# First norm by token tiles, final norm with the store, and neighbourhood attention with its projections spread over its units

## The edit

The first norm and the turning of h to features are one stage, `stage_norm_features`, pipelined over token tiles: ScalarE applies mean and deviation, VectorE one multiplication and one addition with combined rows, TensorE turns the tile, ScalarE copies it from PSUM. The residual's own multiplication and addition with ln1_g and ln1_b are done by VectorE in the route stage. In attention v is made once for all four pairs of heads with 512 output columns, over all eight PSUM banks; q and k of the next pair are made three matmuls at a time, twice in each of the 16 units of the current pair; the loops over the pairs are written out. The final norm sums its squares by tokens on ScalarE after the transposition and multiplies straight from PSUM in the store's pipeline. The diff is cut to added lines and their context; what they replace is in the functions above.

```diff
+def stage_norm_features(nc, I, v, nmean, ss, factor, shift, g, b, h_dram, h2T, ident):
+
+
+    NB = 4
+    with Stage(nc, "ln1") as s:
+        gain, off = s.sb("gain", [P, D]), s.sb("offset", [P, D])
+        rstd, mr = s.sb("rstd", [P, TT]), s.sb("mean_rstd", [P, TT])
+        h2 = s.sb("h2", [P, NB, D])
+        turned = s.ps("turned", [P, NB, KT, P])
...
+                sp.wait_ge(h_done, t + 1)
+                sp.dma_start(view[t], h2[:, t % NB]).then_inc(stored[t % NB], 16)
...
         def _(act):
+            def leave(t):
+                act.wait_ge(ready, t + 1)
+                act.copy(h2T[:, :, t * P:(t + 1) * P], turned[:, t % NB]).then_inc(took, 1)
+
             act.wait_ge(var_ready, 1)
             act.activation(rstd[:], rstd[:], ACT.Sqrt).then_inc(root, 1)
+            act.wait_ge(mr_ready, 1)
+            for t in range(TT):
+                act.activation(v[:, t], v[:, t], ACT.Identity, bias=mr[:, t:t + 1], scale=rstd[:, t:t + 1]).then_inc(norm, 1)
+                if t >= 2:
+                    leave(t - 2)
+            leave(TT - 2)
+            leave(TT - 1)
 
         @block.vector
         def _(dve):
             dve.tensor_scalar(rstd[:], ss[:], 1.0 / D, LN_EPS, ALU.mult, ALU.add).then_inc(var_ready, 1)
             dve.wait_ge(root, 1)
+            dve.reciprocal(rstd[:], rstd[:]).then_inc(r_set, 1)
+            dve.wait_ge(r_set, 1)
+            dve.tensor_tensor(mr[:], nmean[:], rstd[:], ALU.mult).then_inc(mr_ready, 1)
             dve.wait_ge(par, 32)
+            dve.scalar_tensor_tensor(out=gain[:], in0=factor, scalar=1.0, in1=g, op0=ALU.add, op1=ALU.mult).then_inc(rows_set, 1)
+            dve.scalar_tensor_tensor(out=off[:], in0=factor, scalar=1.0, in1=b, op0=ALU.add, op1=ALU.mult).then_inc(off_part, 1)
+            dve.wait_ge(off_part, 1)
+            dve.tensor_tensor(off[:], off[:], shift, ALU.add).then_inc(rows_set, 1)
+
+            def scale(t):
+                dve.wait_ge(norm, t + 1)
+                if t >= NB:
+                    dve.wait_ge(ready, t - NB + 1)
+                    dve.wait_ge(stored[t % NB], 16 * (t // NB))
+                dve.tensor_tensor(h2[:, t % NB], v[:, t], gain[:], ALU.mult).then_inc(scaled, 1)
+
+            dve.wait_ge(rows_set, 2)
+            scale(0)
             for t in range(TT):
+                if t + 1 < TT:
+                    scale(t + 1)
+                dve.wait_ge(scaled, t + 1)
+                dve.tensor_tensor(h2[:, t % NB], h2[:, t % NB], off[:], ALU.add).then_inc(h_done, 1)
+
+        @block.tensor
+        def _(pe):
+            for t in range(TT):
+                pe.wait_ge(h_done, t + 1)
+                if t >= NB:
+                    pe.wait_ge(took, t - NB + 1)
+                rows = h2[:, t % NB].rearrange("p (c k) -> p k c", k=KT)
+                for k in range(KT):
+                    mm = pe.transpose(turned[:, t % NB, k], rows[:, k], ident)
+                mm.then_inc(ready, 1)
...
+            for t in range(TT):
+                dve.tensor_tensor(v[:, t], v[:, t], g[:], ALU.mult).then_inc(v_scaled, 1)
+            for t in range(TT):
+                dve.wait_ge(v_scaled, t + 1)
+                dve.tensor_tensor(v[:, t], v[:, t], b[:], ALU.add).then_inc(v_done, 1)
+            dve.wait_ge(v_done, TT)
...
+def stage_final(nc, hT, gain, ident, out):
+
+    with Stage(nc, "final") as s:
+        o, junk = s.sb("o", [P, 4, D]), s.sb("junk", [P, 2, D])
+        g = s.sb("gain", [P, D])
+        ss, r = s.sb("ss", [P, TT]), s.sb("r", [P, TT])
         turned = s.ps("turned", [P, 4, D])
+        par, ready, ss_ready, var_ready, root, r_ready, o_ready = (s.sem(n) for n in (
...
         @block.tensor
         def _(pe):
             for t in range(TT):
                 if t >= 4:
+                    pe.wait_ge(o_ready, t - 3)
                 for k in range(KT):
+                    mm = pe.transpose(turned[:, t % 4, k * P:(k + 1) * P], hT[:, k, t * P:(t + 1) * P], ident)
                 mm.then_inc(ready, 1)
 
         @block.scalar
         def _(act):
+            def deviation(t):
+                act.wait_ge(var_ready, t + 1)
+                act.activation(r[:, t:t + 1], r[:, t:t + 1], ACT.Sqrt).then_inc(root, 1)
+
+            for t in range(TT):
+                act.wait_ge(ready, t + 1)
+                if t >= 2:
+                    act.wait_ge(ss_ready, t - 1)
+                act.activation(junk[:, t % 2], turned[:, t % 4], ACT.Square, accum_out=ss[:, t:t + 1]).then_inc(ss_ready, 1)
+                if t:
+                    deviation(t - 1)
+            deviation(TT - 1)
 
         @block.vector
         def _(dve):
...
+            dve.wait_ge(par, 16)
+            variance(0)
             for t in range(TT):
+                if t + 1 < TT:
+                    variance(t + 1)
+                dve.wait_ge(root, t + 1)
+                dve.reciprocal(r[:, t:t + 1], r[:, t:t + 1]).then_inc(r_ready, 1)
+                dve.wait_ge(r_ready, t + 1)
+                if t >= 4:
+                    dve.wait_ge(stored[t % 4], 16 * (t // 4))
+                dve.scalar_tensor_tensor(out=o[:, t % 4], in0=turned[:, t % 4], scalar=r[:, t:t + 1], in1=g[:],
+                                         op0=ALU.mult, op1=ALU.mult).then_inc(o_ready, 1)
...
+    HP = 4
+    UNITS = HP * U
+    HALF = KT * P
...
+        (w, wl), wh = s.both("w", [P, 2, 2 * HALF]), s.sb("w_high", [P, 2, 2 * HALF], F32R)
         mask = s.sb("mask", [P, SLOTS, GRID])
+        tb = s.sb("bias", [P, 2, 2, SLOTS, GRID])
+        qT, kT, V = s.sb("qT", [P, 2, SEQ]), s.sb("kT", [P, 2, SEQ]), s.sb("V", [P, TT, NW])
...
+        S, T, O, F = s.ps("S", [P, 3 * NW]), s.ps("T", [P, SEQ]), s.ps("O", [P, NW]), s.ps("F", [P, 2, NW])
...
+            for k in range(KT):
+                sp.dma_start(v_part(w, k), win[:, k, 2 * NW:3 * NW]).then_inc(v_in[k], 16)
...
+            for k in range(KT):
+                pool.wait_ge(v_in[k], 16)
+                pool.tensor_copy(v_part(wh, k), v_part(w, k)).then_inc(m["w_high"], 1)
+                pool.wait_ge(m["w_high"], k + 1)
+                pool.tensor_tensor(v_part(wl, k), v_part(w, k), v_part(wh, k), ALU.subtract).then_inc(m["w_ready"], 1)
+            for i in range(HP):
+                pool.wait_ge(w_in[i % 2], 32 * (i // 2 + 1))
+                for n, c in enumerate((1, 0)):
+                    pool.tensor_copy(part(wh, i, c), part(w, i, c)).then_inc(m["w_high"], 1)
+                    pool.wait_ge(m["w_high"], KT + 2 * i + n + 1)
+                    pool.tensor_tensor(part(wl, i, c), part(w, i, c), part(wh, i, c), ALU.subtract).then_inc(m["w_ready"], 1)
...
+            bank = [F[:, 0], F[:, 1], S[:, 0:NW], S[:, NW:2 * NW], S[:, 2 * NW:], T[:, 0:NW], T[:, NW:], O[:]]
+            for k in range(KT):
+                pe.wait_ge(m["w_ready"], k + 1)
+                for t in range(TT):
+                    rows = slice(t * P, (t + 1) * P)
+                    pe.matmul(bank[t], uh[:, k, rows], v_part(wh, k), start=(k == 0), stop=False)
+                    pe.matmul(bank[t], uh[:, k, rows], v_part(wl, k), start=False, stop=False)
+                    mm = pe.matmul(bank[t], ul[:, k, rows], v_part(wh, k), start=False, stop=(k == KT - 1))
+                if k % 4 == 3:
+                    mm.then_inc(m["v_used"], 1)
+            pe.wait_ge(m["v_used"], 2)
+            pe.sem_inc(m["v_ps"], 1)
+
+            def projections(i):
+                for n, (c, half) in enumerate(((1, 0), (0, 0), (0, 1), (1, 1))):
+                    cols = slice(half * NW, half * NW + NW)
...
                     for k in range(KT):
+                        at = slice(k * P, (k + 1) * P)
                         for a, b in ((wh, uh), (wh, ul), (wl, uh)):
+                            mm = pe.matmul(F[:, n % 2], part(a, i, c)[:, at], b[:, k, cols], start=(k == 0 and a is wh and b is uh),
+                                           stop=(k == KT - 1 and a is wl))
+                        if k == KT - 1:
+                            mm.then_inc(m["f_ps"], 1)
+                        yield
+
+            def scores(g):
+                i, u = g // U, g % U
+                p, hh, row, n, slot = window(g)
...
+                if g >= 2:
+                    pe.wait_ge(m["m_set"], g - 1)
+                q, k0 = qT[:, hh, p * P:(p + 1) * P], row * GRID
+                main = k0 + (GRID if hh and n > NW else 0)
+                mm = pe.matmul(scores_of(hh, NW), q, kT[:, i % 2, main:main + NW], start=True, stop=True)
+                if n > NW:
+
+                    pe.wait_ge(m["m_set"], g)
+                    at, tail = (NW, k0 + NW) if hh == 0 else (2 * NW - GRID, k0)
+                    mm = pe.matmul(S[:, at:at + GRID], q, kT[:, i % 2, tail:tail + GRID], start=True, stop=True)
+                mm.then_inc(m["s_ps"], 1)
+
+            def turn_out(pp):
+                pe.wait_ge(m["y_sb"], 2 * pp + 2)
+                pe.transpose(T[:, 768:768 + P], yt[:, pp % 2], ident).then_inc(m["yT_ps"], 1)
+
```

(175 more changed lines are left out.)

256 lines of the change are left out of this document (72 added, 184 removed).

## What the kernel has to compute

```python
# first block, between the mixer and the experts
x = layer_norm(DEEPNORM_ALPHA * x + (1.0 + gt1) * y, ln1_g[l], ln1_b[l])
h = x * (1.0 + sc2) + sh2
y = hierarchical_moe(h, ...)          # routed from h; x is the residual
...
# second block, 8 heads of 64 on a grid of 16 x 64 tokens, window 8 x 16
z = rms_norm_2(h, mix_norm[i]) @ w_in[i]
q, k, v, s_in, gates = jnp.split(z, splits, axis=-1)
sc = jnp.einsum('bchd,brcwhd->bhcrw', qr, kn) * scale + bias[None]
pr = jax.nn.softmax(sc, axis=-1)
out = jnp.einsum('bhcrw,brcwhd->bchd', pr, vn)
...
# the last step
return rms_norm_2(h, final_norm)
```

## Baseline

| what | value |
| --- | --- |
| time, median of 3 executions | 4690.48 us (4690.40 to 4694.99) |
| the profiled execution: its time / its span | 4696.06 us / 4694.3 us |
| busy in the span: PE / DVE / ACT / POOL | 3804.4 / 1504.4 / 799.8 / 892.7 us |
| first norm: its first VectorE instruction starts | 988.58 us |
| last matrix of the next stage (h by features) copied, VectorE | starts 1059.79 us |
| route: its first VectorE instruction starts | 1067.13 us |
| attention: first memset, start | 2887.03 us |
| attention: first weights converted on GpSimd, from landing | 2898.68 to 2908.15 us |
| attention: first score matmul, start | 2956.8 us |
| attention: last TensorE instruction (start) and first of the next stage | 3302.31 and 3320.32 us |

### Its profile

The page is one execution under the profiler, slowest core; times in us unless marked ns, Lnnn a source line. Parts: engine busy times, 40 slices in busy tenths (PEclk is TensorE's granted clock), DMA queues, the critical chain, the costliest instruction groups (busy, mean ns, idle before and its releaser), DMA issues. The chain is left out here.

```text
span 4694.3 us, 44174 instructions
## 1 busy us (share of the span) xinstructions
PE 3804.4 (81%) x16964; PEld 2824.0 (60%) x16964; DVE 1504.4 (32%) x2443; ACT 799.8 (17%) x1184; POOL 892.7 (19%) x543
## 2 busy tenths in 40 slices
PE   5968888744999499999923665999897999999976
PEld 3536777534444388877721443777564788877754
DVE  1124555662111431112257662233101231111244
ACT  0123333310111400001110111232101100001121
POOL 0002222011110233223302002010122323223310
PEclk7988999865999799999966887999998999999988
DMA  5015000411999411112111001110211211112111
GB/s 184 23 22 233 10 10 1 163 66 35 346 364 364 164 46 54 45 36 85 45 54 32 15 11 41 26 39 12 54 40 58 81 54 45 45 45 76 45 42 53
DMA packets 356736, 371.26 MB, mean 79 GB/s; under 512 B 66278, under 2 KB 294901, under 8 KB 356086
## 3 DMA queue, kind: packets, MB, share of 16 engines
q1 hardware_dynamic: 341160, 312.85, 21.2%
q0 software_dynamic: 9792, 35.55, 2.1%
q10 hardware_dynamic: 5648, 20.97, 1.1%
HBM read 302.02 MB, written 64.95 MB: 78 GB/s over the span
## 5 line engine op out<-in xcount | busy, mean ns | idle before, releaser
L2179 PE MATMUL ffn_in_acc<-uT_halves,ffn_in_w_high 128*128 128x512 f32 x1344 | 523.7, 390 | 0.0
L2180 PE MATMUL ffn_in_acc<-hT_halves,ffn_in_w_high 128*128 128x512 f32 x1344 | 522.9, 389 | 0.0
L2124 PE MATMUL ffn_in_acc<-uT_halves,ffn_in_w_halves 128*128 128x512 f32 x1408 | 429.0, 389 | 0.0
L2325 PE MATMUL ffn_out_acc<-uT_halves,ffn_out_w_high 128*128 128x512 f32 x704 | 279.1, 396 | 43.9 <-POOL ffn_out_w_halves L2280 29.3
L2124 PEld LDWEIGHTS ffn_in_acc<-uT_halves,ffn_in_w_halves 128*128 128x128 f32 x1408 | 264.3, 188 | 55.0
L2217 DVE TENSOR_TENSOR ffn_in_scaled<-ffn_in_acc,ffn_in_rms 128x1024 f32<-128x1024 f32 x44 | 53.9, 1225 | 729.6 <-PE ffn_in_acc L2124 729.5
L2180 PEld LDWEIGHTS ffn_in_acc<-hT_halves,ffn_in_w_high 128*128 128x128 f32 x1344 | 252.3, 188 | 52.8 <-issue 0.5
L2179 PEld LDWEIGHTS ffn_in_acc<-uT_halves,ffn_in_w_high 128*128 128x128 f32 x1344 | 252.3, 188 | 52.7 <-issue 0.5
L2326 PE MATMUL ffn_out_acc<-uT_halves,ffn_out_w_high 128*128 128x512 f32 x704 | 277.9, 395 | 0.0
L1565 PE MATMUL moe_gu<-moe_w_gate_up,moe_xT 128*128 128x512 f32 x512 | 227.6, 598 | 2.3 <-ACT moe_xT L1608 2.3
L2329 PE MATMUL ffn_out_acc<-uT_halves,ffn_out_w_halves 128*128 128x512 f32 x704 | 220.3, 394 | 0.0
(11 more groups left out here) (648 smaller groups left out, 6885.3 us busy)
## 6 DMA issues: line engine op xcount, KB each, us to landing
moe_w_gate_up<-in_moe_w_gate_dram SPq DMA_DIRECT2D x32, 1024.0 KB, 7.9
moe_w_gate_up<-in_moe_w_up_dram SPq DMA_DIRECT2D x32, 1024.0 KB, 12.6
moe_w_down<-in_moe_w_down_dram SPq DMA_DIRECT2D x32, 1024.0 KB, 11.1
y_rows<-squares SPq DMA_DIRECT2D x6, 4096.0 KB, 33.7
ffn_in_w<-in_ffn_w_gate_dram SPq DMA_DIRECT2D x44, 512.0 KB, 4.2
ffn_in_w<-in_ffn_w_up_dram SPq DMA_DIRECT2D x44, 512.0 KB, 5.4
ffn_out_w<-in_ffn_w_down_dram SPq DMA_DIRECT2D x44, 512.0 KB
y_rows<-moe_y ACTq DMA_DIRECT2D x32, 512.0 KB, 7.7
```

The lines of the kernel that those rows point to most:

```text
L2124: mm = pe.matmul(acc[:, j, q, cols], ww[:, j, k], src[:, kk, cols], start=first, stop=last)
L2179: pe.matmul(acc[:, j, q, cols], wh[:, j, k], high[:, kk, cols], start=(kk == 0), stop=False)
L2180: pe.matmul(acc[:, j, q, cols], wh[:, j, k], low[:, kk, cols], start=False, stop=False)
L2325: pe.matmul(acc[:, q, cols], wh[:, j, f, o], ah[j][:, f, cols], start=first and f == 0, stop=False, skip_group_check=True)
```

## Forecast, written ahead of the run

The prediction put all three places on one path of stages behind barriers, with TensorE bounding attention's units. Savings of 70, 38 and 26 us made 134, a little taken off for stalls: 4560 us, range 4535 to 4598.

## On the chip

Change in run time: -3.5%.

The kernel takes 4531.55 us (median of 4 executions, 4527.24 to 4532.70) where the kernel before took 4692.73 us (4690.40 to 4696.80). The ratio is 0.9654, with a 95% interval of 0.9637 to 0.9671: 161 us or 3.5% less.

What follows compares the result with a forecast made beforehand.

Steps and rivals of the forecast that it cites:

- V once with 512 columns: Attention: v made once takes 44 us instead of about 90, saving 46; TensorE also starts about 15 us earlier.
- The passages: Attention, between pairs: stops of about 3 us fall away three times; filled idle time gives some 6 us more.
- masks and key copies: Attention, inside the units: a cost of about 6 us set against the savings.
- TensorE bounds the units: Attention, first pair: TensorE is busy 46.7 of the units' 52.3 us, so it sets their time.
- interleaving hides little: Attention units: inserted q and k matmuls only fill TensorE's few idle microseconds.
- First norm: Norm ahead of route, 78 us before: two passes per tile, 20 us, plus 9 ahead and 4 behind; some 38 less.
- The slow multiplication: First norm: VectorE's multiplication takes 3.24 us beside GpSimd and 1.23 otherwise.
- The residual's 18.3 us of passes: Route stage: 16 passes, forecast at 20 us, fit into the 27.3 us VectorE waits for the logits.
- The end: Final norm and store, 52 us before: 5 to start, 16 for tiles, 5 for the last store; about 26 less.
- The sum: Whole kernel: attention, first norm and end together save 134 us, with a little taken off.
- the allowance for unseen stalls: Whole kernel: a little taken off the 134 us for stalls not seen; no separate size given.
- The feared case: Attention: all 64 units take 6.5 us, not 3.1 to 4.5; about 165 us more, end at 4725; slower given 0.02.

## Afterwards

### Why the prediction was right in direction and too small

The main cause of the 161 us is attention, with 96.6 of the 164.3 us between the profiled spans; with the old attention put back alone the kernel took 4631.75 us, 100 us more. It has two parts: v made once, and the passages between the pairs of heads.

**V once with 512 columns: right in its sum, with its largest term 6 us too high.** The forecast took 46 us off some 90 us of work on v, and a start 15 us earlier, 61 us together. With only v changed in the old attention, attention shrank from 447.4 to 386.3 us, 61.1 us. But the work on v had been four times 21.5 us, as the stretch of 23 us that the forecast read for it also held matmuls of k and copies; it is 46.2 us now, 40 us less. The start is 16.2 us earlier (19.1 instead of 35.3 us from the stage ahead). The other 5 us are what is left, after small losses elsewhere, of 6 us in the three passages: from the last unit to the first they shrank from 54.8, 55.4 and 55.4 us to 31.1, 32.7 and 31.1, more than by the 21.5 us of v, as v is no longer copied there and the clock fell less often. That these 5 us make up for the term read too high is luck. The cause of the 40 us is the width: with 128 columns a float32r matmul took 0.111 us at 2.4 GHz, with 512 columns 0.227, and when v was made once by narrow matmuls at the full clock, the kernel took 38.7 us more. The Trainium skill says in "TensorE: Matmul & The Clock Gate", section "Back-to-back issue gap", that the spacing of a stream of matmuls is set by the weight load and the matmul together, with about 81 ns at 128 and 131 ns at 512 columns. The trace agrees in kind, that narrow matmuls pay for their weight loads (busy in 74.00 of 74.00 us); its numbers, 111 and 227 ns for float32r, are the ones that hold here.

**The passages: this step failed.** The forecast said "the stops between pairs fall away, about 3 us three times. Idle time filled gives some 6 us. Against this stand masks and key copies inside the units, about 6 us": 9 us in all. The runs showed 35.6 us beyond v made once. The forecast had priced a stop by the one wait that the profile names, for the copies of q, k and v, and only at the three inner passages. In the kernel before, a passage cost some 9.4 us beyond its matmuls and one unit, and the wait was 3.2 us of it. From the attention in which only v is changed to the new one there are three steps. The first, 24.8 us, came with q and k copied in halves under running matmuls and the last output of a pair turned within the next pair's first units. By the traces 7.4 us of it are the copies at the three passages and 4.3 us the turn. Another 7.4 us lie ahead of the first unit: TensorE had waited 2.7 us for v (0.9 after the step) and 2.1 us for q and k there, and had run at a clock of 0.57 for 4.0 us. The other 5.6 us are clock, slightly shorter units and the end. These parts are read from traces, and no run changes one of them alone. The second step, keeping the chain of units running into the next pair, gave 8.3 us. The third, spreading q and k over the units, gave 2.5 us. The masks and key copies, priced at 6 us, cost nothing that can be seen: in the middle units the distance from unit to unit grew from 3.30 and 3.19 us to 4.70 and 4.59, with and without a mask in them, and six matmuls of 0.227 us make 1.36.

That TensorE bounds the units and that interleaving hides little was right: with q and k made in one piece, the units running on, the kernel lost 4.2 us. But interleaving and doing away with the stop are two things, and the second was worth far more.

**First norm: near in its sum, by luck.** Forecast 38 us less, measured 34.9 from its first instruction to the first one of the route stage (78.6 to 43.7 us). But the forecast's terms, 9 us ahead, 20 of passes and 4 behind, make 33 us, and so 45 us less and not 38; that 38 came near is luck. Measured were 9.0, 24.4 and 10.3 us. The last term was taken too small: behind the last pass VectorE stands still for 10.3 us, up to the landing of route's tables. The passes take 3.3 us per tile in the middle and not 2.5, as VectorE waits 1.98 us in every second tile for ScalarE: that engine has the next tile's normalisation queued behind the copy of a turned tile, and so waits for TensorE first. The slow multiplication was priced by the right cause: before, it took 3.24 us in the seven tiles in which GpSimd worked beside it and 1.23 us in the first, where GpSimd had not begun; now it takes 1.23 us in all tiles, and GpSimd has no part. The Trainium skill says in "GPSIMD Engine Reference", section "1. Specifications", that GpSimd shares its SBUF interfaces with VectorE and contends with VectorE instructions of two SBUF inputs; the trace agrees, as this multiplication has two. The residual's 18.3 us of passes fit under the logits, with 9.05 us to spare.

**The end: right in kind, 3 us too small.** Forecast 26 us less with 2 us per tile; measured 29.1 us. Its three terms were 5 us to start, 16 for the tiles and 5 for the last store; measured were 7.6, 11.4 and 3.6 us. A tile takes 1.45 us and not 2, of which 1.28 is VectorE's product.

**The sum.** 70 + 38 + 26 = 134 us was forecast, and some taken off. Measured between the profiled spans were 96.6 us, 35.8 (the norm with the start of route), 29.1 and 2.8 elsewhere. The 27 us too little in attention are nearly the whole error; the allowance for unseen stalls made it larger. The feared case, units of 6.5 us by a longer chain or by code loading, did not come: the middle units took 4.7 us, and TensorE was busy in 70.10 of 70.10 us.

### What to carry to other kernels

Price a boundary between two rounds of a pipeline by the distance from the last ordinary unit of one round to the first of the next, less the work in between, and not by the one wait that the profile names: it also holds the running out, the refilling, and what the clock loses. Here that was 9.4 us, and the named wait 3.2. If a product is made again in each round with few columns, make it once with 512: at 0.111 against 0.227 us for a fourth of the columns it cost twice the time here. And look at a boundary before spreading work over units that TensorE already fills: spreading gave 2.5 us of attention, while the two steps before it (copies hidden under matmuls and the last output turned later, then the chain kept running) gave 33.

### What the runs showed of the hardware

TensorE's clock did not rise under a stream of float32r matmuls with 128 columns that began at 1.2 GHz: 768 of them, busy in 163.74 of 163.80 us, were all granted 0.50. Behind 24 matmuls of 512 columns, under which the clock rose from 0.50 to 1.00 before the first narrow one, 665 such narrow ones were all granted 1.00. So the same instructions kept either level; what came before them decided, and it cost 85 us. The Trainium skill says in "TensorE: Matmul & The Clock Gate", section "What's actually happening", that a busy TensorE soon gets the full clock; the measurement differs for this stream, and decides.

In attention of the kernel before, TensorE waited four times 3.2 us for copies, and in each of the four waits or right behind it the clock fell to half for a while (0.65 over the next 4.9 us in one passage, 0.50 over the next 5.5 us in another). With only v changed it waited four times 2.1 us, and the clock stayed at 1.00 behind each. There it fell behind a wait of 2.7 us (0.57 over the next 4.0 us), but also in one of three alike passages in which TensorE had only stood for 0.7, 0.4 and 0.5 us between short matmuls (0.56 over the next 3.7 us). So the longest wait alone does not tell whether the clock falls; what decides was not tried.
